# One instruction region for each layer, and layer 1's expert operands packed by their real size

## What was changed

There are two parts. First, the block is opened once for a layer, and the three stages add their instructions to it; apart from indentation, each stage changes in one line, and the mixer's GpSimd stream gets one wait. Second, in layer 1 only, `h_parts`, `h2` and `s_all` are allocated for 256 tokens instead of 512; the room makes five more row buffers available from the first slot (11), 15 in all from slot 58 on, and the query blocks stand at every fifth slot.

```diff
             with own:
-                shared = {**S, "sem": stage_sem, "own": own}
-                for stage in (modulation, mixer, peer):
-                    stage(l, shared)
+                with nc.Block() as block:
+                    shared = {**S, "sem": stage_sem, "own": own, "block": block}
+                    for stage in (modulation, mixer, peer):
+                        stage(l, shared)
...
-    with nc.Block() as block:
+    block = S["block"]
...
+        pool.wait_ge(S["h_low"], KT)
         pool.memset(hid[HID:HID + 1, 3, :], 1.0).then_inc(ones_row, 1)
...
-    h_parts = [placed("h_high", 16, KT, NT * P), placed("h_low", 32, KT, NT * P)]
-    h2 = at(48, NT, D)
+    h_parts = [placed("h_high", 16, KT, NQ), placed("h_low", 24 if last_layer else 32, KT, NQ)]
+    h2 = at(48, NQT, D)
     raw = at(64, 2, KT, SC)
-    s_all = at(80, NT, HP, NKEYS)
+    s_all = at(80, NQT, HP, NKEYS)
...
-    EARLY_AT, LATE_AT = (152, 160, 168, 176, 184, 192), (16, 24, 32, 40, 64, 72)
+    if last_layer:
+        EARLY_AT, LATE_AT = (152, 160, 168, 176, 184, 192, 32, 40, 56, 96, 104), (16, 24, 64, 72)
+    else:
+        EARLY_AT, LATE_AT = (152, 160, 168, 176, 184, 192), (16, 24, 32, 40, 64, 72)
     rows = [at(kib, 2 * D) for kib in EARLY_AT + LATE_AT]
     NE, NR = len(EARLY_AT), len(EARLY_AT + LATE_AT)
-    N_EARLY = 36
+    N_EARLY = 58 if last_layer else 36
...
-    BLOCK_EVERY = 3
+    BLOCK_EVERY = 5 if last_layer else 3
```

More of the change, by code:

```diff
@@ new lines, in _, with ada, turned @@
+    @block.tensor
+    def _(pe):
+        def ada(k):
+            pe.wait_ge(chunk_in[k], 16)
+            last = ada_rounds(pe, S, ada_w[k], ADA_BANK, k)
+            if k == KT - 1:
+                last.then_inc(ada_ready, 1)
+        def turned(k):
+            if k >= XT_BANKS:
+                pe.wait_ge(h_raw, k - XT_BANKS + 1)
+            for t in range(NT):
+                last = pe.transpose(ps[:, xt_bank(k), t * P:(t + 1) * P], x[:, t, k:D:KT], ident[:])
+            last.then_inc(xt_ps, 1)
+        if l == 0:
+            pe.wait_ge(silu_ready, 1)
+            for k in range(4):
+                ada(k)
+            pe.wait_ge(x_in, 16)
+            pe.wait_ge(ctx_in, 16)
+        for k in range(XT_BANKS):
+            turned(k)
+        if l == 0:
+            for k in range(4, KT):
+                ada(k)
+        turned(XT_BANKS)
@@ new lines, in mixer, with _, load, chunks @@
+    block = S["block"]
+    @block.sync
+    def _(sp):
+        def load(i):
+            if i >= AHEAD + 2:
+                sp.wait_ge(low_ready, i - 1 - AHEAD)
+            kind, c0 = blocks[i]
+            if kind == "out":
+                src = a["w_out"][l, c0 // SC]
+            elif kind == "in":
+                src = a["w_in"][l, c0 // SC]
+            else:
+                br, c0 = c0
+                src = a[("w_br_a", "w_br_b", "w_br_c")[br]][l, c0 // (2 * SC)]
+            sp.dma_start(raw[:, i % 2].rearrange("p k n -> p (k n)"), src).then_inc(raw_in[i % 2], 16)
+        mod = S["scratch"]["mod"][l]
+        def chunks(c0, c1):
+            for c in range(c0, c1):
+                if c >= NB:
+                    sp.wait_ge(ada_used, c - NB + 1)
+                layer, r = ROUNDS[c // KT]
+                sp.dma_start(ada_w[c % NB], a["w_ada"][layer, KT * r + c % KT].rearrange("p (j n) -> p j n", j=ADA_COLS)
+                             ).then_inc(chunk_in[c % NB], 16)
+        def store(n):
+            sp.wait_ge(ada_added, ADA_COLS * (n + 1))
+            layer, r = ROUNDS[n]
+            for j in range(ADA_COLS):
+                c0 = (ADA_COLS * r + j) * BC
+                sp.dma_start(S["scratch"]["mod"][layer][:, c0:c0 + BC], brows[n][32 * j:32 * j + 2, :]
+                             ).then_inc(mod_stored, 16)
+        sp.wait_ge(S["first_low"], 2)
+        load(AHEAD)
+        load(AHEAD + 1)
+        chunks(0, 3)
+        for n, (layer, r) in enumerate(ROUNDS):
+            for j in range(ADA_COLS):
+                c0 = (ADA_COLS * r + j) * BC
+                sp.dma_start(brows[n][32 * j:32 * j + 2, :], a["b_ada"][layer, c0:c0 + BC].partition_broadcast(2)
+                             ).then_inc(brow_in, 16)
+        sp.dma_start(dec, a["k_decay"]).then_inc(tables_in, 16)
+        chunks(3, 5)
+        load(AHEAD + 2)
+        chunks(5, 9)
+        sp.dma_start(FF, a["k_fwd"]).then_inc(tables_in, 16)
+        load(AHEAD + 3)
+        chunks(9, 13)
+        load(AHEAD + 4)
+        chunks(13, 17 if need_ctx else 16)
+        store(0)
+        sp.dma_start(F, a["k_fwd"][:, 0:4:2, 0:FREQ_TILES, :]).then_inc(dft_in, 16)
+        sp.dma_start(G, a["k_inv"]).then_inc(dft_in, 16)
+        load(AHEAD + 5)
+        if need_ctx:
+            chunks(17, 20)
+        store(1)
+        if need_ctx:
+            chunks(20, 21)
+            load(AHEAD + 6)
+            chunks(21, N_CHUNKS)
+            store(2)
+        for i in range(AHEAD + (7 if need_ctx else 6), N_PROJ):
+            load(i)
+        sp.wait_ge(mod_stored, 16 * len(ROUNDS) * ADA_COLS)
+        sp.wait_ge(hy_done, NS)
+        sp.dma_start(bias.rearrange("p h q k -> p (h q k)"), a["na_bias"][l]).then_inc(bias_in, 16)
+        for i in range(N_PROJ, N_MAIN):
+            load(i)
+        sp.wait_ge(o_ready, len(pairs))
+        for s in range(NS):
+            sp.dma_start(g1[:, s, :], mod[s, 2 * D:3 * D].partition_broadcast(P)).then_inc(vec_in, 16)
+        sp.dma_start(ln_g, a["ln1_g"][l].partition_broadcast(P)).then_inc(vec_in, 16)
+        sp.dma_start(ln_b, a["ln1_b"][l].partition_broadcast(P)).then_inc(vec_in, 16)
+        for i in range(N_MAIN, N_MAIN + 2):
+            load(i)
+        for i in range(N_MAIN + 2, N_BLOCKS):
+            load(i)
+        sp.wait_ge(merged, 3 * KT)
+        for s in range(NS):
+            sp.dma_start(mod2[0][:, s, :], mod[s, 4 * D:5 * D].partition_broadcast(P)).then_inc(mod2_in, 16)
+            sp.dma_start(mod2[1][:, s, :], mod[s, 3 * D:4 * D].partition_broadcast(P)).then_inc(mod2_in, 16)
@@ new lines, in block_low, with _, low @@
+    def block_low(pool, low, i):
+        pool.wait_ge(high_ready, i + 1 - AHEAD)
+        low(parts_of(i)[1][:], raw[:, i % 2].rearrange("p k n -> p (k n)"), parts_of(i)[0][:], low_ready)
+    @block.gpsimd
+    def _(pool):
+        def low(dst, whole, high, sem_):
+            pool.tensor_tensor(dst, whole, high.bitcast(f32), ALU.subtract).then_inc(sem_, 1)
+        pool.wait_ge(S["h_low"], KT)
+        pool.memset(hid[HID:HID + 1, 3, :], 1.0).then_inc(ones_row, 1)
+        pool.wait_ge(ones_row, 1)
+        for i in range(AHEAD, N_PROJ + 2):
+            block_low(pool, low, i)
+        for n in range(3):
+            pool.wait_ge(y_high, n + 1)
+            low(y_parts[n][1][:], ys[n], y_parts[n][0][:], y_low)
+        for i in range(N_PROJ + 2, N_MAIN - 1):
+            block_low(pool, low, i)
+        for i in range(N_MAIN - 1, N_BLOCKS):
+            block_low(pool, low, i)
@@ new lines, in peer, with _, load @@
+    block = S["block"]
+    @block.sync
+    def _(sp):
+        mod = S["scratch"]["mod"][l]
+        def load(r):
+            if r >= 2:
+                sp.wait_ge(low_ready, 2 * (r - 1))
+            sp.dma_start(raw[:, r % 2].rearrange("p k n -> p (k n)"), a["peer_w_q"][l, r]).then_inc(raw_in[r % 2], 16)
+        sp.wait_ge(S["out_ps"], NQT)
+        load(0)
+        sp.dma_start(skn, a["peer_sub_keys"][l].rearrange("q k d -> k q d")).then_inc(key_in, 16)
+        for r in range(1, PEER_H):
+            load(r)
+        sp.wait_ge(q_ps, HP)
+        for s in range(NS):
+            sp.dma_start(g2[:, s, :], mod[s, 5 * D:6 * D].partition_broadcast(P)).then_inc(vec_in, 16)
+        sp.dma_start(ln_g, a["ln2_g"][l].partition_broadcast(P)).then_inc(vec_in, 16)
+        sp.dma_start(ln_b, a["ln2_b"][l].partition_broadcast(P)).then_inc(vec_in, 16)
+        if last_layer:
+            for t in range(NQT):
+                sp.wait_ge(norm_done, t + 1)
+                sp.dma_start(S["out"][0, t * P:(t + 1) * P, :], x[:, t, :]).then_inc(stored, 16)
+            sp.wait_ge(stored, 16 * NQT)
@@ new lines, in _, with low, block_low @@
+    @block.gpsimd
+    def _(pool):
+        table = a["peer_rows"].rearrange("l e d -> (l e) d")
+        def low(dst, whole, high, sem_):
+            pool.tensor_tensor(dst, whole, high.bitcast(f32), ALU.subtract).then_inc(sem_, 1)
+        def block_low(c):
+            pool.wait_ge(high_ready, c + 1)
+            split = lambda z: z.rearrange("p (k n) -> p k n", k=KT)
+            low(split(w_parts[c % 2][1][:]), raw[:, c // 2 % 2, :, (c % 2) * P:(c % 2 + 1) * P],
+                split(w_parts[c % 2][0][:]), low_ready)
+        for c in range(2):
+            block_low(c)
+        for c in range(2, C0):
+            block_low(c)
+        for n in range(N_SLOTS):
+            if n == 0:
+                block_low(C0)
+                block_low(C0 + 1)
+            for c in range(C0 + 2, HP):
+                if n == block_at(c - 2) + NE + 2:
```

(296 more changed lines are left out.)

1549 lines of the change are left out of this document (596 added, 953 removed).

## What the kernel has to compute

```python
def peer(h, w_q, sub_keys, u_tab, v_tab):        # n tokens, K = 16, 8 heads
    q = (hf @ w_q).reshape(n, PEER_HEADS, 2, PEER_DKEY // 2)
    s = jnp.einsum('nhpd,pkd->nhpk', q, sub_keys)
    s_top, i_top = lax.top_k(s, K)
    cand = s_top[:, :, 0, :, None] + s_top[:, :, 1, None, :]
    cand_idx = i_top[:, :, 0, :, None] * PEER_NKEYS + i_top[:, :, 1, None, :]
    best, pos = lax.top_k(cand.reshape(n, PEER_HEADS, K * K), K)
    idx = jnp.take_along_axis(cand_idx.reshape(n, PEER_HEADS, K * K), pos, axis=-1)
    g = softmax_f32(best)
    a = jax.nn.gelu(jnp.einsum('cd,chkd->chk', hc, u_tab[idx]), approximate=False)
    return jnp.einsum('chk,chkd->cd', a * g, v_tab[idx])
```

## Where the time went without the edit

| | before |
|---|---|
| median of 3 runs | 3329.7 us |
| the profiled execution, its time | 3323.0 us |
| its span | 3321.2 us |
| PE busy | 2267.4 us (68%) |
| DVE busy | 1996.6 us (60%) |
| POOL busy | 1347.9 us (41%) |
| ACT busy | 890.2 us (27%) |
| queue of the indirect gathers | 805.36 MB, 58.9% of 16 engines' span |

### Its profile

How to read it: one execution, slowest core, us unless ns; L and a number is a source line. 1 busy time by engine, 2 the same in 40 slices (tenths; PEclk the granted TensorE clock), 3 DMA queues, 4 the chain that set the end, 5 groups by cost and what they waited for, 6 DMA issues and landing times. The chain is left out here.

```text
span 3321.2 us, 36463 instructions
## 1 busy us (share of the span) xinstructions
PE 2267.4 (68%) x13236; PEld 1183.0 (36%) x13236; DVE 1996.6 (60%) x4957; ACT 890.2 (27%) x2054; POOL 1347.9 (41%) x905
## 2 busy tenths in 40 slices
PE   5999899877755555655565555489887575556555
PEld 3577577675411111111111111258687441111111
DVE  2334811356577787777777776534514667778765
ACT  1212732213222222222222221222632232222221
POOL 1213043414544444444444544133164354454442
PEclk7999999998877677678777877699998797767777
DMA  7812012316899999999999999372133599999997
GB/s 271 315 44 102 14 64 89 127 53 263 332 421 421 421 421 421 421 421 421 421 419 414 421 420 419 155 293 102 39 127 133 193 354 421 421 421 421 421 421 300
DMA packets 140361, 978.02 MB, mean 294 GB/s; under 512 B 18065, under 2 KB 19123, under 8 KB 23701
## 3 DMA queue, kind: packets, MB, share of 16 engines
q0 software_dynamic: 110592, 805.36, 58.9%
q1 hardware_dynamic: 26576, 169.29, 13.7%
q10 hardware_dynamic: 3012, 1.04, 0.1%
HBM read 974.48 MB, written 1.15 MB: 294 GB/s over the span
## 5 line engine op out<-in xcount | busy, mean ns | idle before, releaser
L1705 PE MATMUL ps<-arena 64*64 64x512 f32 x6144 | 1088.2, 840 | 825.0 <-ACT arena L1457 823.5
L1395 POOL DMA_INDIRECT arena<-in_peer_rows,arena x768 | 900.6, 1173 | 1038.2 <-PE ps L1705 936.4
L1593 DVE SCALAR_TENSOR_TENSOR arena<-arena 128x1024 f32<-128x1024 f32 x768 | 939.5, 1231 | 390.7 <-DMA arena<-in_peer_rows,arena 389.3
L1705 PEld LDWEIGHTS ps<-arena 64*64 64x64 f32 x6144 | 251.8, 172 | 1632.9 <-ACT arena L1457 1331.2
L637 POOL TENSOR_TENSOR mixer_w_low<-arena,mixer_w_high 128x2048 fp32r<-128x2048 f32 x66 | 308.8, 4678 | 507.7 <-ACT mixer_w_high L658 507.6
L1457 ACT ACTIVATE arena<-ident,arena 128x64 f32<-128x64 f32 x768 | 225.3, 340 | 416.1 <-DVE arena L1618 416.1
L1486 ACT ACTIVATE arena<-arena 128x2 f32<-128x2 f32 x384 | 78.0, 203 | 946.5 <-DVE arena L1593 945.9
L358 PE MATMUL ps<-mixer_h_high,mixer_w_high 128*128 128x512 f32 (+1 forms) x704 | 151.6, 359 | 29.7 <-PEq L235 19.8
L1618 DVE TENSOR_TENSOR arena<-arena 128x2 f32<-128x2 f32 x384 | 81.3, 212 | 141.4 <-ACT arena L1486 133.5
L658 ACT ACTIVATE mixer_w_high<-arena 128x2048 fp32r<-128x2048 f32 x66 | 125.8, 1906 | 90.9 <-PEq L1005 90.9
L358 PE MATMUL ps<-mixer_h_low,mixer_w_high 128*128 128x512 f32 (+1 forms) x704 | 140.7, 343 | 0.0
(11 more groups left out here) (224 smaller groups left out, 3024.7 us busy)
## 6 DMA issues: line engine op xcount, KB each, us to landing
arena<-in_w_in SPq DMA_DIRECT2D x54, 1024.0 KB, 4.9
arena<-in_w_ada SPq DMA_DIRECT2D x48, 1024.0 KB, 8.2
arena<-in_peer_w_q SPq DMA_DIRECT2D x16, 1024.0 KB, 5.6
arena<-in_peer_rows,arena POOLq DMA_INDIRECT x768, 22.5
arena<-in_w_out SPq DMA_DIRECT2D x8, 1024.0 KB, 4.7
arena<-mod SPq DMA_DIRECT2D x12, 512.0 KB, 5.8
arena<-in_na_bias SPq DMA_DIRECT2D x2, 2048.0 KB, 9.5
arena<-in_w_br_a SPq DMA_DIRECT2D x4, 1024.0 KB, 4.8
```

What stands on the lines that cost most here:

```text
L1395: pool.indirect_dma_start(out=rows[buf_of(n)], out_offset=None, in_=table, in_offset=bass.IndirectOffsetOnAxis(ap=idx[:, t % 2, s:s + 1], ...
L1593: dve.scalar_tensor_tensor(out=rows[b][:, 0:D], in0=rows[b][:, 0:D], scalar=1.0, in1=h2[:, t, :], op0=ALU.mult, op1=ALU.mult, accum_out=ac ...
L1705: ins = pe.matmul(acc(t)[side, bank, :], diag[own, n % ND, :], rows[b][own, D + half * 512:D + (half + 1) * 512], start=n % SLOTS == 0, st ...
```

## Timing with the edit

Change in run time: -1.0%.

| | before | after |
|---|---|---|
| median of the timed runs | 3328.53 us (4 runs) | 3295.45 us (4 runs) |
| ratio, 95% interval | | 0.9898 (0.9884 to 0.9912) |
| the profiled execution, its time | 3323.0 us | 3294.66 us |
| its span | 3321.2 us | 3292.9 us |

The change takes 33.1 us off by the medians; the interval of the ratio is 29 to 39 us. The two profiled executions differ by 28.3 us, because the one of before lies 5.5 us under the median of its timed runs.

What follows compares the result with a forecast made beforehand. The prediction took waits for the last engine at stage ends, and gathers at 421 GB/s in the expert stages, as the limits. It summed 3329.7 - 20 - 14 = 3296 us, range 3283 to 3310 in 8 of 10 cases.

Steps and rivals of the forecast that it cites:

- four stage ends: Two ends in each layer, where every engine waits for the last: about 4 and 6 us each, 20 us in all.
- layer 1's gathers: Layer 1's experts, 2640 to 2740 us: eleven buffers and sparser query blocks keep the queue full, 14 of some 18 us.
- The ends from modulation to mixer: Before each layer's mixer: without the barrier the first mixer product needs only h's high parts, about 4 us off.
- The ends from mixer to experts: After each layer's output projection: first tile's transposes, split and query weights' loads fill TensorE's idle time; query projection 6 us earlier.
- The rival, late query weights: Layer 1's experts: five weight loads land behind eleven queued gathers, blocks wait 60 us in all, 3370 us; slower given 0.04.

## Afterwards

### Why the prediction was right, and where a step of it was off

The prediction was 3296 us (3283 to 3310), by 20 us from four stage ends (two in each layer) and 14 us from layer 1's gathers. Measured were 3295.45 us, 33.1 us less than before.

The main cause of the gain is in two parts of about equal size, each shown by a run of its own. The shared region alone takes 19.3 us off (ratio 0.9948), the packing of layer 1's operands alone 15.9 us (0.9950).

**The ends from modulation to mixer, 4 us each: right.** The forecast said that the first mixer product needs only the high parts of h (each operand is split into a high part and a low rest), so it need not wait for the other engines at the stage's end. It starts 4.13 us earlier in layer 0, and gains 4.13 more in layer 1 (a lead of 11.20 after one of 7.07). From the last high part to that product 4.08 and 4.07 us passed in the two layers before, and 0.14 in both after, so each of these ends gains 3.9 us.

**The ends from mixer to experts, 6 us each: the wait that it named went as forecast, but the term is too large.** The last tile that VectorE normalises goes into the query projection, the experts' first product. From that tile to the first query product the time falls from 11.16 to 4.06 us in layer 0, and from 10.50 to 4.70 in layer 1, so 7.1 and 5.8 us. What the step left out is that the barrier had kept GpSimd idle during the last tile's normalisation. Without it the query weights arrive early, GpSimd splits them at once, and VectorE's additions and products of 128x1024 beside it take 3.25 us instead of 1.23: twice in layer 0, once in layer 1. That delays the last tile by 4.0 and 2.0 us. From VectorE's first operation on the last tile to the first query product the two ends therefore gain only 3.1 us in layer 0 (21.76 to 18.71) and 3.8 in layer 1 (21.10 to 17.32). With GpSimd's split held until the tile was ready, every such operation took 1.23 us again, and the same two stretches took 14.66 and 15.31 us, 7.1 and 5.8 less than before.

So the four ends give 3.9 + 3.9 + 3.1 + 3.8 = 14.7 us where the sum had 20, and 20.8 with the split held. The first query product of layer 1 shows the same: its lead is 14.6 us, and 19.6 with the split held. Such a lead between two executions is good to a few us only, as the changed kernel and three runs that differ from it only in layer 1's experts reached that product between 2582.68 and 2589.02 us; the stretches inside one execution repeated to 0.02 us in these four.

In the Trainium skill, the page "SBUF — State Buffer", section "Who interferes with whom", says that a VectorE instruction with two SBUF inputs contends with a GpSimd instruction that reads SBUF, over ports that only one of them holds at a time. The trace agrees: in layer 1 GpSimd's split ran from 2573.29 to 2575.80 us, and the VectorE product that had started at 2573.64 ended at 2576.88, 1.08 us after the split's end, where one takes 1.23 us alone.

**Layer 1's gathers, 14 us of 18: the size was right, one of its two causes was not.** From the first gather to the store the time fell from 691.64 to 677.67 us, by 13.97; over the runs it was 691.64 and 694.44 us with the old buffers and spacing, and 676.13 to 680.50 with eleven buffers. The forecast put it down to eleven buffers and sparser query blocks together. With eleven buffers and the old spacing, the stretch from the first query product to the store takes 706.09 us, as with the new one (705.74); with the old buffers and the old spacing it takes 719.48 before, and 722.45 where the shared region is added; with six buffers and the new spacing 725.26. So it is the buffers. A buffer is given back only after its gather, its dot product, the GELU, the diagonal and TensorE's sum, which stands behind a query block now and then. At 421 GB/s a slot of 1 MB lasts 2.49 us, so six buffers cover a way round of 15 us and eleven one of 27 us. In the trace before, a buffer's next gather was issued 20.0 us after its last one (median over the first 36 slots), so six were too few. The median gather took 8.6 us to land with six buffers and 12.9 with eleven; with 40 and 44 gathers issued in 114 us, that makes about three on the way at a time and about five (an estimate from these numbers), and the longer queue keeps the engines of the DMA full.

**The rival, late query weights (3370 us): it did not come about.** It said that the five remaining weight loads would land behind eleven queued gathers, 27 us late. Two of its steps failed. Only two of the five loads were issued after the first gather, at 2652.89 and 2683.48 us; the third of the five had gone out at 2608.74, ahead of that gather (2612.18). And those two took 9.0 us at most to land, against 9.6 before, when fewer gathers were on the way. Nor were eleven queued, but about five, as the other buffers held rows that had landed. GpSimd waited 2.4 us in all for weights between 2600 and 2760 us. The loads go through another queue, and over the runs those beside gathers took 8.2 to 10.0 us with six buffers and 8.9 to 10.4 with eleven, so their time hardly changed with the gathers' backlog.

**The hit on the total is in part luck.** The two terms, as the traces show them, add to 14.7 + 14.0 = 28.7 us and would have given 3301 us, inside the range but 5 us above the forecast's 3296. The medians moved by 33.1 us (29 to 39); the two profiled executions differ by 28.3 us. What makes up the 4 us between the traced terms and the medians is not shown.

### What to carry to other kernels

Barriers between stages hide two things: waits that the next stage does not need, and neighbours that they keep apart. When one is removed, list what starts earlier on each engine, and check whether it disturbs the work that is still on the path; holding one such piece back can be worth more than starting it. For a stage that is paced by gathers, compare the way round of a buffer, from one gather into it to the next, with the time of one transfer times the number of buffers, and test whether the spacing of the other work matters before paying for it.

### What the runs showed of the hardware

GpSimd's subtraction of 128x1024 and VectorE's operations of the same size with both inputs in SBUF held each other up: VectorE's took 3.25 us instead of 1.23, and GpSimd's two took 5.80 instead of 4.68. The weight loads beside VectorE did not do that: with GpSimd's split held back, VectorE's took 1.23 us while a load was under way.

Direct loads of 1 MB did not wait for the backlog of gathers on the GpSimd queue. Over the runs they took 8.2 to 10.0 us to land beside about three gathers on the way (six buffers) and 8.9 to 10.4 beside about five (eleven buffers), which last 12 us by themselves at 421 GB/s. Three such loads just ahead of the first gather took 4.7 to 4.9 us.
